# adaLN in two parts: shift 1 and scale 1 first, the other four chunks as single rows beside the mLSTM's forward sweep

**Profiler page.** The page is one execution under the profiler, slowest core; times in us unless marked ns, Lnnn a source line. Parts: engine busy times, 40 slices in busy tenths (PEclk is TensorE's granted clock), DMA queues, the critical chain, the costliest instruction groups (busy, mean ns, idle before and its releaser), DMA issues. The chain is left out here.

```text
span 2142.7 us, 36536 instructions; the slowest of 8 cores (2122.7 to 2142.7 us)
## 1 busy us (share of the span) xinstructions
PE 1716.9 (80%) x12211; PEld 1079.6 (50%) x12342; DVE 916.6 (43%) x1763; ACT 724.3 (34%) x1577; POOL 546.8 (26%) x589
## 2 busy tenths in 40 slices
PE   3785888888687307979937777569999899999998
PEld 1333666667445205656614444458787344444443
DVE  0112655677455305757716656214545323132323
ACT  0003545665366303535515555203232212121211
POOL 4001222545467601223336555001010100000000
PEclk9897999999899758999968888879999999999999
DMA  9773556655754597999673332754446903030201
GB/s 229 179 235 104 124 129 144 153 189 157 194 154 153 98 126 85 161 152 164 142 134 97 83 94 74 199 134 130 109 137 176 274 32 98 1 99 1 79 1 59
DMA packets 263951, 272.25 MB, mean 127 GB/s; under 512 B 181363, under 2 KB 191603, under 8 KB 263032
## 3 DMA queue, kind: packets, MB, share of 16 engines
q1 hardware_dynamic: 247256, 229.29, 39.3%
q0 software_dynamic: 16512, 40.61, 14.2%
HBM read 202.59 MB, written 91.52 MB: 137 GB/s over the span
## 5 line engine op out<-in xcount | busy, mean ns | idle before, releaser
L1637 PE MATMUL ps<-sb_ws,sb_wm 128*128 128x256 bf16 x1536 | 173.5, 277 | 43.8 <-DMA sb_ws<-u_scr 43.8
L1637 PEld LDWEIGHTS ps<-sb_ws,sb_wm 128*128 128x128 bf16 x1536 | 152.4, 99 | 65.0 <-issue 44.1
L326 POOL TENSOR_TENSOR sb_u<-sb_xt,sb_SHSC 128x1024 bf16<-128x1024 f32 x34 | 80.0, 2352 | 376.0 <-DVE sb_xt L636 376.0
L1683 PE MATMUL ps<-sb_u2T,sb_wm 128*128 128x512 bf16 x753 | 165.6, 379 | 0.8
L159 PE MATMUL ps<-sb_wa,sb_srep 128*128 128x512 f32 x256 | 119.5, 628 | 53.8 <-DMA sb_wa<-w_ada 46.0
L1800 DVE TENSOR_TENSOR sb_ws<-sb_ws,ps 128x512 bf16<-128x512 f32 x88 | 60.4, 688 | 215.2 <-PE ps L1683 213.4
L1127 PE MATMUL ps<-sb_wm,sb_uo 128*128 128x512 bf16 x240 | 82.6, 517 | 74.4 <-DVE sb_mwT L1365 39.9
L1728 ACT ACTIVATE sb_ws<-ps 128x512 f32<-128x512 f32 x88 | 52.2, 597 | 220.1 <-PE ps L1683 217.5
L1057 PE MATMUL ps<-sb_wm,sb_uc 128*128 128x512 bf16 x527 | 118.7, 379 | 2.8 <-DVE sb_macc L1301 1.2
L1683 PEld LDWEIGHTS ps<-sb_u2T,sb_wm 128*128 128x128 bf16 x768 | 75.1, 98 | 90.7
L1694 PE MATMUL ps<-sb_wb,sb_ws 128*128 128x512 bf16 x502 | 115.0, 379 | 5.3 <-DVE sb_ws L1800 4.8
(11 more groups left out here) (232 smaller groups left out, 3511.0 us busy)
## 6 DMA issues: line engine op xcount, KB each, us to landing
sb_wa<-w_ada SPq DMA_DIRECT2D x48, 512.0 KB, 10.6
sb_xs<-x SPq DMA_DIRECT2D x32, 512.0 KB, 4.5
wfi_bf<-w_ffn_in POOLq DMA_DIRECT2D x16, 704.0 KB, 13.6
u_scr<-sb_u SPq DMA_DIRECT2D x34, 256.0 KB, 4.7
st_scr<-sb_stash SPq DMA_DIRECT2D x16, 512.0 KB, 3.5
sb_xt<-st_scr SPq DMA_DIRECT2D x16, 512.0 KB, 3.5
v_scr<-sb_mv SPq DMA_DIRECT2D x16, 512.0 KB, 7.6
sb_vin<-v_scr SPq DMA_DIRECT2D x16, 512.0 KB, 4.2
```

The lines of the kernel that those rows point to most:

```text
L326: pool.tensor_tensor(out=u[i % 3][:], in0=xt[i % 2][:], in1=SH[c_], op=ALU.add).then_inc(s["u"], 1)
L1637: mm = pe.matmul(pb[:, cc * 256:(cc + 1) * 256], lhsT=w_[:, kc, c + cc * 128:c + cc * 128 + 128], rhs=rhs[:, kc, :], start=(kc == 0), stop ...
L1683: mm = pe.matmul(pb[:, :], lhsT=w_[:, kc, c:c + 128], rhs=u2T[q % 2][:, kc, :], start=(kc == 0), stop=(kc == 7))
```

**Starting point.**

- median of 3 runs: 2141.82 us (2140.43 to 2316.06)
- the profiled execution's own time: 2143.79 us
- its slowest core (core 4), span: 2142.7 us
- the other cores' spans: 2122.7 to 2138.8 us
- PE busy in the span: 1716.9 us (80%)
- DVE, ACT, POOL busy: 916.6, 724.3, 546.8 us
- mean granted clock of TensorE, core 4: 0.921
- DMA: 272.25 MB, mean 127 GB/s

**Computes.**

```python
silu_c = jax.nn.silu(c); silu_cc = jax.nn.silu(c_ctx)
mod   = (silu_c  @ w_ada[i] + b_ada[i])[:, None, :]      # w_ada is 1024 x 6144, float32
mod_c =  silu_cc @ w_ada[i] + b_ada[i]
sh1, sc1, g1, sh2, sc2, g2 = jnp.split(mod, 6, axis=-1)
u   = _modulate(_rms_norm(x, norm1_g[i]), sh1, sc1)      # first thing done
u_c = _modulate(_rms_norm(h_ctx, norm1_g[i]), sh1c, sc1c)
mix, mix_c = _mixer(u, u_c, w_in[i], ...)                # GLA and mLSTM, both directions
x = x + g1 * mix                                         # last stage only
x = x + g2 * _swiglu(_modulate(_rms_norm(x, norm2_g[i]), sh2, sc2), w_ffn_in[i], w_ffn_out[i])
```

**Patch.**

`ada_phase` makes chunks 0 and 1 only. All 16 pieces of `w_ada` have their own semaphore; PE takes a piece as it lands and adds it into the eight PSUM banks, which hold the eight results (two chunks, latent and context, two halves) at once. SP's first issue is now `scc` (the 8 KB of c), then the first chunk, then the constants and three bias rows (eight before), then the second chunk. POOL loads the narrow weights first and the wide ones (L128 to L131 of the new file) when the first chunk of `w_ada` has landed; the phase no longer waits for them, `gla_phase` does (`s_gw`).

The other four chunks are made in the forward sweep, in 16 quarters q of 256 columns, one for each chunk of the sweep. Quarter q needs two loads of 512 KB (`load_ada(2q)` and `load_ada(2q+1)`, rows of 1 KB, three buffers of 512 KB); PE does 8 float32 matmuls with a stationary operand of one column, so that the result is a single row, in `ps[5]`; DVE adds the bias and for scale 2 also the norm weight; SP stores the 1 KB to `mod_scr`.

For room, buffers are placed anew: the weights of GLA and of mLSTM share one tile `big` (`w`, `wm`, `wmo`), `SHSC`/`wG` overlay its upper part, the GLA's `yb` and the tail's `uTt` share `uT0`, and the sweep's small rows lie in tiles that are dead by then. These renamings are left out of the diff.

```diff
+        def ada_phase(st, SHSC, w, wg, wup, sccs, s_gw):
...
             def on_sp():
+                sp.dma_start(out=scc[:], in_=cct_d[:, :, :]).then_inc(s_scc, 16)
-                for g in range(6):
-                    if g >= 2:
-                        sp.wait_ge(s_used, g - 1)
+                for g in range(2):
                     for kc in range(8):
-                        sp.dma_start(out=wa[g % 2][:, kc, :], in_=wada_d[kc * 128:(kc + 1) * 128, g * D:(g + 1) * D]).then_inc(s_wa[g % 2], 16)
+                        sp.dma_start(out=wa[g][:, kc, :], in_=wada_d[kc * 128:(kc + 1) * 128, g * D:(g + 1) * D]).then_inc(s_wa[g * 8 + kc], 16)
                     if g == 0:
-                        for n, voff in enumerate((5136, 6160, 0, 1024, 7184, 8208, 9232, 10256)):
+                        sp.dma_start(out=cst[:], in_=cst_d[:, :]).then_inc(s_cst, 16)
+                        sp.dma_start(out=vpp[:], in_=vpp_d[:, :]).then_inc(s_cst, 16)
+                        for n, voff in enumerate((5136, 6160, 7184)):
                             sp.dma_start(out=bbc[n][:], in_=vbc_d[0:1, voff:voff + 1024].to_broadcast([128, 1024])).then_inc(s_bbc, 16)
-                sp.wait_ge(s_G, 16)
-                sp.wait_ge(s_sc, 6)
-                for n in range(4):
-                    sp.dma_start(out=mod_scr[n:n + 1, :], in_=modr[n][0:1, :]).then_inc(s_mst, 16)
-                sp.wait_ge(s_mst, 64)
             def on_pool():
+                pool.wait_ge(s_wa[7], 16)
+                for n, c, k in ((1, 512, 512), (2, 1024, 1024), (3, 0, 512)):
+                    for kc in range(8):
+                        pool.dma_start(out=w[:, kc, c:c + k], in_=win_d[kc * 128:(kc + 1) * 128, c:c + k]).then_inc(s_gw[n], 16)
-                pool.wait_ge(s_w, 41 * 16)
             def on_pe():
+                for g in range(2):
+                    for kc in range(8):
+                        pe.wait_ge(s_wa[g * 8 + kc], 16)
+                        for c_ in range(2):
+                            for half in range(2):
+                                mm = pe.matmul(ps[4 * g + 2 * c_ + half][:, :], lhsT=srep[c_][:, kc, :], rhs=wa[g][:, kc, half * 512:(half + 1) * 512],
                                                start=(kc == 0), stop=(kc == 7))
...
+        def mlstm_phase(st, wm, wmo, uT0, sccs):
+            def load_ada(n):
+                q, hk = n // 2, n % 2
+                if n >= 3:
+                    sp.wait_ge(s_au, n - 2)
+                c = a_chunk(q) * D + q % 4 * 256
+                sp.dma_start(out=awa[n % 3], in_=wada_d[hk * 512:(hk + 1) * 512, c:c + 256].rearrange("(k p) c -> p k c", p=128)).then_inc(s_awa[n % 3], 16)
+                if hk == 0:
+                    if q >= 2:
+                        sp.wait_ge(s_aev, q - 1)
+                    sp.dma_start(out=ab[q % 2][0:1, 0:256], in_=vbc_d[0:1, a_bias(q):a_bias(q) + 256]).then_inc(s_ab[q % 2], 16)
...
             def on_sp():
...
+                load_ada(0)
+                load_ada(1)
                 for b in range(3):
                     sp.wait_ge(s_vst[b], 16 * len([j for j in range(1, NJ) if j % 3 == b]))
...
                 for L in range(2):
                     load2(L)
+                sp.wait_ge(s["kv"], len(upd))
+                load_ada(2)
                 for L in range(16):
+                    for n in (2 * L + 3, 2 * L + 4):
+                        if n < 32:
+                            load_ada(n)
+                    store_ada(L)
                     if L + 2 < 16:
                         load2(L + 2)
                     sp.wait_ge(s["y"], L + 1)
...
             def on_pe():
+                def adaln(q):
+                    if q:
+                        pe.wait_ge(s["n2"], q)
+                        pe.wait_ge(s_aev, q)
+                    for kc in range(8):
+                        n = 2 * q + kc // 4
+                        if kc % 4 == 0:
+                            pe.wait_ge(s_awa[n % 3], 16 * (n // 3 + 1))
+                        mm = pe.matmul(ps[5][0:1, 256:512], lhsT=sccs[:, kc, 0:1], rhs=awa[n % 3][:, kc % 4, :], start=(kc == 0), stop=(kc == 7))
                 scores(0)
+                adaln(0)
                 gate(0)
                 for L in range(16):
+                    pe.wait_ge(s_aev, L + 1)
                     outs(L)
                     if L < 15:
                         kv2(L)
                         scores(L + 1)
+                        adaln(L + 1)
                         gate(L + 1)
             def on_dve():
                     hsum(L)
                     if L < 15:
                         masks(L + 1)
+                        adaln(L + 1)
                     youts(L)
```

More of the change, by code:

```diff
@@ L106, in ada_phase @@
             s_cst, s_scc, s_silu, s_bbc = sem("cst_in"), sem("scc_in"), sem("silu_c"), sem("bbc_in")
-            s_wa = [sem("wa0_in"), sem("wa1_in")]
-            s_srep, s_used, s_gmm, s_G = sem("srep"), sem("wa_used"), sem("gmm"), sem("Gadd")
-            s_sc = sem("scaled")
-            rows = [(0, 0, SHb[0], 0), (0, 1, SHb[1], 0), (1, 0, SCb[0], 1), (1, 1, SCb[1], 1), (2, 0, modr[0], 2), (3, 0, modr[1], 5), (4, 0, modr[2], 6), (5, 0, modr[3], 3)]
+            s_wa = [sem("wa%d_in" % i) for i in range(16)]
@@ L226, in gla_phase @@
             ssq = alloc(st, "ssqG", [128, 12], F32)
-            yb = [alloc(st, "yb%d" % i, [128, D], BF16) for i in range(2)]
+            yb = [flat(uT0)[:, i * D:(i + 1) * D] for i in range(2)]
             G, gnorm = [xs[0], xs[1]], xs[2]
@@ L1126, in gate @@
                         for kc in range(8):
-                            mm = pe.matmul(pb[:, :], lhsT=uo[L % 2][:, kc, :], rhs=wm[:, kc, O0 + half * 512:O0 + half * 512 + 512], start=(kc == 0), stop=(kc == 7))
+                            mm = pe.matmul(pb[:, :], lhsT=uo[L % 2][:, kc, :], rhs=wmo[:, kc, half * 512:half * 512 + 512], start=(kc == 0), stop=(kc == 7))
                         mm.then_inc(s["op"], 1)
@@ L1423, in youts, with adaln @@
                     e.then_inc(s["y"], 1)
+                def adaln(q):
+                    dve.wait_ge(s_au, 2 * q + 2)
+                    dve.wait_ge(s_ab[q % 2], ab_cnt(q))
+                    if q >= 2:
+                        dve.wait_ge(s_ar[q % 2], 16 * (q // 2))
+                    dve.tensor_tensor(out=ar[q % 2][0:1, :], in0=ps[5][0:1, 256:512], in1=ab[q % 2][0:1, 0:256], op=ALU.add).then_inc(s_aev, 1)
+                    if a_chunk(q) == 4:
+                        dve.wait_ge(s_aev, q + 1)
+                        dve.scalar_tensor_tensor(out=ar[q % 2][0:1, :], in0=ar[q % 2][0:1, :], scalar=1.0, in1=an[q % 2][0:1, 0:256], op0=ALU.add, op1=ALU.mult).then_inc(s_asc, 1)
                 masks(0)
+                adaln(0)
                 for L in range(16):
@@ L1455, in mlstm_phase, with tail @@
             on_sp(); on_pool(); on_pe(); on_act(); on_dve()
-        def tail(st, wm):
+        def tail(st, wm, wmo, uT0):
             wb2 = alloc(st, "wb2", [128, 8, 2048], BF16)
@@ L1476, in lay @@
                 return a.rearrange("p (a b) -> p a b", b=shape[-1]) if len(shape) == 2 else a
-            uTt, ygT, ymT = [lay("A", (8, 256), BF16) for _ in range(3)]
+            uTt = uT0[:]
+            ygT, ymT = [lay("A", (8, 256), BF16) for _ in range(2)]
             sg = lay("A", (16, 256), F32)
@@ L1567, in on_sp @@
                 loads(0)
[L1568 removed]
+                for n, (dst, c) in enumerate(((wmo, 0), (wb2, 0), (wb2, 1024))):
                     for kc in range(8):
```

168 lines of the change are left out of this document (94 added, 74 removed).

**Predicted.** Bounds: ada_phase before the GLA's barrier; in the sweep, a ring over PE with waits for masks and half-clock gates. Front -99, opening +6, chunks -10 from 2143.8 gave 2041, 2039 from the median; forecast 2040 us, range 2024 to 2082.

**Effect.** Change in run time: -4.7%.

The changed kernel takes **2040.2 us** in the median of four runs (2037.6 to 2045.1). Beside it the kernel before ran four times with a median of 2172.66; two of these runs (2203.5 and 2316.1) fell into a slower state that some executions show, and are left out of the ratio, which is **0.953** (95% interval 0.950 to 0.956). The forecast was 2040. The profiled execution took 2039.2 us, its span is 2038.1 on core 7.

A forecast was written before the change was run, and what follows sets the result against it.

The forecast's parts named there:

- ada_phase on PE: In ada_phase, PE starts at 9.5 us, works 58.5 us, gets 3 us for late pieces and ends at 71.
- the rival of a front at half clock: Pauses between pieces keep PE's clock down in ada_phase: PE ends at 121 us, total 2091; chance 0.04.
- ada_phase, the end: After PE, DVE's last result at 75 us plus 1 us to the GLA: 76, phase 101 us shorter.
- GLA's opening: At the GLA's start, x loads run beside the rest of POOL's casts: 2 us lost.
- The bound of 8 us: Upper limit of the loss at the GLA's start from x loads beside POOL's casts, taken as 0 to 8 us.
- even 20 us more would only be reached at 95: Against late wide weights holding up the GLA: done near 75 us, wanted near 96; cost at most 8 us, chance 0.04.
- Opening of the sweep: Before the forward sweep's first gate, two loads (1.05 MB) ahead of uo in SP's queue cost +6 us, between 0 and 15.
- The chunks: In the forward sweep, gates start 0.7 us late but gain 1.4 at full clock: -0.7 us a chunk, -10 over 14.
- The others: In the sweep's chunks, DVE's adds, SP's issues and the w_ada loads cost 0 us.
- the second rival: Sweep loads come late, landing in 10.6 us: +1.6 us a chunk, +22, total 2073; chance 0.12.
- the slower one: Sweep loads landing in 20.6 us, a period of 21.4, eat the front's gain of 93 us; chance 0.03.
- The rivals at 2072 and 2073: Forward sweep: the clock falls under the narrow matmuls (2072, chance 0.15), or the loads come late (2073, chance 0.12).

The follow-up runs named there:

- whole chunks: Changed kernel, but PE in ada_phase waits for all eight pieces of a w_ada chunk before its first matmul; GLA starts at 84.2 us against 76.8 (median of cores).
- loads only: Changed kernel without the forward sweep's narrow matmuls, their loads, waits, adds and stores kept; gates 14.75 us apart, forward sweep 278.5 us.

**Why the prediction was right, and where it was not.**

The number is met by more luck than the terms allow. In the medians of the cores the phases moved by 109.3 us where the sum has 103; the slowest core's span moved by 104.6 and the median core's by 110.8, and 2040 lies within what single runs differ by (2037.6 to 2045.1). What follows goes by the terms.

*ada_phase on PE.* Start at 7.55, not 9.5; 57.7 us of work, not 58.5; and the 3 us for late pieces were not needed, for the row has no gap: PE ended at 65.2 where 71 stood. The granted clock was at 1.00 from the first windows on, so the rival of a front at half clock is out: the pieces came faster than PE used them. What the Trainium skill says of such a loop (page "TensorE: Matmul & The Clock Gate", section "Loop structure matters more than you think") speaks of a PE that waits, which this one did not after its first matmul. DVE's tail took 3.2 of the 4 us.

*ada_phase, the end.* This step failed. "POOL has nothing but those issues ahead of the barrier" counts what POOL issues, but the barrier also waits until its transfers have landed. The sum had the casts done "near 75 us" and did not let the barrier wait for them; measured are 72.3 on core 7, the end at 75.3, and the barrier's own price is the 1 us that was put in (1.00 with V's casts moved, and 1.00 with whole chunks). PE's 6 us too many and the missing 6 us of waiting cancelled, by luck: 76 forecast, 75.3 measured. With PE's end forecast right, the phase's end would have stood at 69.5, 5.9 us too early.

*GLA's opening.* 17.8 us to the first matmul became 16.7 on the cores shown, 17.1 became 17.7 in the median of the cores; +2 was forecast. The bound of 8 us was wrong in what it rests on: in the changed kernel the barrier keeps casts and x loads apart, and where they do meet, it costs 18 us (34.7 against 16.7), as V's casts behind the barrier showed. That "even 20 us more would only be reached at 95" missed that the casts delay the transposing loads, which are wanted sooner than the weights.

*Opening of the sweep.* +6 forecast, +3.0 measured in the median of the cores, +4.2 on the slowest ones. What the step names is there, its size was too large: behind the two loads SP's issue of the four transposes takes 16.9 us in the median instead of 5.7, but the last of them lands only 2.0 us later (34.9 instead of 32.9). The loads do land "ahead of `uo`", 31 and 33 us after their issue on core 7, but by 1.2 to 1.3 us alone, too late for all of the narrow matmuls to run in that wait: the gate starts 0.9 us behind `uo` where it had started 0.2 behind it. With the loads early the opening fell to 31.1. Shown is that the loads hold up the issue of `uo`; how much of the 3.0 us is theirs is less sure, for openings of the same kernel differ by as much: in the medians of eight runs with the loads ahead `uo` is in after 31.1 to 35.7 us (median 34.1), in the three without them after 29.5, 30.8 and 32.9.

*The chunks.* -0.7 us each forecast, -0.96 measured (14.76 to 13.80), 13.70 with nothing but matmuls added. The terms were a gate starting 0.7 us late and 1.4 us back; the gate got back 1.46, and the pipeline starts each group some 0.1 us before the last one's end. (1168.41 + 3.49 is 1171.90, not 1171.95; it changes nothing.) The whole phase moved by -8.8 where -4 stood: +3.0 for the opening, -11.8 for the rest. The rule of the Trainium skill cited there (page "TensorE: Matmul & The Clock Gate", section "Why this matters for your kernels"), that pauses between bursts bring the clock back to half, agrees with the trace in both directions: 624 ns a record in the gate behind a pause (loads only, core 1), 379 without one, though the matmuls that fill it have one column of weights.

*The others.* DVE's add, SP's issues and the loads at 0: the loads are hidden (13.74 without them), PE waits at most 0.9 us in all for them beyond the opening, and `awa` lands in 4.9 us in the sweep, far below the 10.6 of the second rival and the 20.6 of the slower one. The rivals at 2072 and 2073 are out, the first by the clock of 1.00 in the gate. The tail's -3.2 us has no step; nothing was tried on it.

**What to carry to other kernels.**

Look at what a barrier waits for on every queue, not only at what stands in front of it on the engines: transfers that no one asked to wait for set the end of a phase here. In this kernel a pause of 3 us ahead of a burst of matmuls could be filled with work for nothing, and even with useless work to advantage, but only ahead of the burst and not behind it. Before a transfer is moved out of a phase, ask which small loads that are waited for at once it will run beside: large casts held those up at the GLA's start and at the sweep's opening, cost the GLA what they saved ahead of it when Q's were spread over its steps, and did little harm in the one place that had 40% of the DMA engines idle and no load waited for at once. A load that is moved there goes into a queue too: two of 512 KB ahead of `uo` made SP's issue of it three times as long.
